# A decoder trunk on eight cores: three Blocks become one, the sparse branch's first steps are reordered, six splittings change engine, and the output bank is zeroed two steps later

## The chip, the cores and the metric

The kernel runs on the 8 cores of one Trainium2 chip, two dies of four. Core c computes the 128 output tokens of block c. The cores do not exchange data. The metric is the device time in microseconds of the slowest core.

## What is computed

One layer of a hybrid decoder, batch 1, 1024 tokens, width 1024, all in float32:

```python
h = _rms(x, ln_mix_g[l])
proj = h @ w_in[l]
o_gla = _gla(gq, gk, gv, ga, gr, ...)          # chunked linear attention, 4 heads of 128
o_sb = _stick_breaking(sq, sk, sv)             # 4 heads of 128, all keys before the query
o_nsa = _nsa(nq, nkc, nvc, nks, nvs, ...)      # 8 heads of 64: compressed, selected, window
g_a, g_b, g_c = jnp.split(jax.nn.sigmoid(mgate), N_BRANCHES, axis=-1)
merged = (g_a * (o_gla @ w_br_gla[l]) + g_b * (o_sb @ w_br_sb[l]) + g_c * (o_nsa @ w_br_nsa[l]))
x = x + merged @ w_out[l]
h = _rms(x, ln_mlp_g[l])
x = x + jnp.square(jax.nn.relu(h @ w_up[l])) @ w_down[l]
```

In the sparse branch (`_nsa`) each query attends to 63 compressed keys, to a window of 512 keys and to 8 selected blocks of 64 keys. The blocks are chosen by the summed compressed probabilities. In the stick-breaking branch (the stick branch from here) the weight of a key depends on the sum over all later keys, so its key blocks are walked one after the other with a running sum.

## The kernel before

**Weights.** All large weights stream from HBM in slots of 512 KB (a tile `stage`, 128x1024 float32). Each slot is split into two fp32r parts, a high part `wh` (line 267 on ScalarE, line 265 on GpSimd) and a low part `wl = stage - wh` (line 279, on VectorE or GpSimd). A product then takes three matmuls per 128x128 block (wh x hH, wh x hL, wl x hH). The smallest piece is a *product unit*, six matmuls of 512 columns at line 302. There are three pairs wh/wl at first, and seven from the middle of the sparse branch on. A pair is free again when the products of its slot are done (`w_used`), a stage when its low part is made (`w_low`).

**The stages of the program.** Each stage has one instruction list per engine, written out by hand.

- `project_keys_values_decays` is a Block of its own. It makes the keys, values and decays and the projections of the own tokens.
- `gla_and_compression` is a second Block: linear attention, the compressed keys, the key projection of the stick branch (its products fill TensorE) and the splitting of the sparse branch's keys and queries.
- `sparse_attention`, `stick_breaking` and `merge_and_mlp` share a third Block. Inside a Block an engine goes from one list to the next with one branch. Between two Blocks all five engines meet at a barrier.

The semaphores of the first Block are cleared by SyncE in the second (`clear(sp, used)`, 61 instructions) and used again in the third, which is why the order rows below show names such as `xt_in7` for waits of the sparse branch.

**The sparse branch** has 17 units (N = 17, one compressed, then window and selected in turn) and 19 steps s. In step s TensorE makes the scores of unit s, some product units that only fill (value projection SV, then SQ and two merge gates), turns the probabilities of unit s-1 (`turn`) and makes the output of unit s-2. Unit 0 is the compressed one: VectorE adds the bias (line 1639), takes the maximum (1641 to 1643), ScalarE makes the exponentials (1609), and `cmp_normal` on VectorE (1669 to 1675) normalises and multiplies by the gate `grev`. The first turn of TensorE (line 1479) waits for that. VectorE starts this chain only after `wait_ge(g_ok, 1)`, that is when ScalarE has copied the gates which TensorE turned at line 1516:

```python
if s == 0:
    for x_ in todo[:2]:
        product_unit(pe, *x_, hH, hL)
    pe.matmul(bank[TURN][:, 0:24], const("flip"), gatef[:, :], ...).then_inc(g_turned, 1)
    scores(s)
    for x_ in todo[2:]:
        product_unit(pe, *x_, hH, hL)
```

Seventeen slots are split here from `late` on. ScalarE makes their high parts in steps given by `highs[s]`, GpSimd all their low parts.

**The stick branch** has 8 key blocks and 11 steps. ScalarE takes the scores out and makes exponential and logarithm, VectorE makes the softplus (line 1892, and 1896 for the first block), its two parts (1902, 1904) and the argument (1909), TensorE adds the running sums into bank R (1794, 1795, 1803, 1804). In step 0 VectorE also makes `oNL` (line 1921), the low part of the sparse branch's output, out of bank 6 (`OUT`). TensorE zeroes that bank (line 1816) at the start of step 1, after `wait_ge(sparse_low, 1)`. `values(s - 3)` first adds into it in step 3.

**Merge and MLP** stream the rest of the slots.

Of the kernel before, what the change touches and what calls it, by code (L numbers as in the profile page):

```python
# [13 lines left out]
P = 128  # L14
ALU = mybir.AluOpType
# [9 lines left out]
S = 1024  # L25
# [55 lines left out]
def build(nc, x, w, out):  # L81
    ctx = ExitStack()
    with ctx:
# [414 lines left out]
        def project_keys_values_decays():  # L498
# [48 lines left out]
            with nc.Block() as block:  # L547
                @block.sync
                def _(sp):
                    def column_tiles(first, last):  # L550
                        for k in range(first, last):
                            sp.dma_start(xt[k][:, :], w["xt"][k * P:(k + 1) * P, :]).then_inc(xt_in[k], 16)

                    def slots_in(first, last):
                        for s in todo[first:last]:
                            load(sp, s)

                    def first_layer(n):
                        if n < 2:
                            sp.wait_ge(cum_out, GH)  # L560
                        else:
                            sp.wait_ge(w1_used, n - 1)
                        src = w["nsa_wk1"] if n < CHUNKS else w["nsa_wv1"]
                        c = 4 * (n % CHUNKS)
                        sp.dma_start(w1[n % 2][:, :, :], src[:, c:c + 4, :]).then_inc(w1_in[n % 2], 16)

                    first, half = slots[0], KVA.ncols
                    sp.dma_start(run(first)[:, 0:half], KVA.src(0)[:, 0:half]).then_inc(first_slot_in, 16)
                    sp.dma_start(gT[:, :], w["ln_mix_g"]).then_inc(gain_in, 16)
                    sp.dma_start(xt[0][:, 0:HALF], w["xt"][0:P, 0:HALF]).then_inc(first_tokens_in, 16)  # L570
                    sp.dma_start(xt[0][:, HALF:S], w["xt"][0:P, HALF:S]).then_inc(xt_in[0], 16)
                    sp.dma_start(run(first)[:, half:2 * half], KVA.src(0)[:, half:2 * half]).then_inc(w_loaded[first.stage], 16)
                    column_tiles(1, 2)
                    slots_in(1, 2)
                    column_tiles(2, 4)
                    slots_in(2, 3)
                    column_tiles(4, 6)
                    slots_in(3, 4)
                    column_tiles(6, KT)
                    slots_in(4, 5)  # L580
                    sp.dma_start(cst[:, :], w["cst"]).then_inc(const_in, 16)
                    sp.dma_start(wa2_in[:, :], w["gla_w_a2"]).then_inc(small, 16)
                    sp.dma_start(ba[:, :], w["gla_b_a"]).then_inc(small, 16)
                    slots_in(5, 7)
                    for dst, src in ((gnorm, "gla_norm_g"), (qgain, "nsa_q_norm_g"), (kgain, "nsa_k_norm_g")):
                        sp.dma_start(dst[:, :], w[src].partition_broadcast(P)).then_inc(gains_in, 16)
                    sp.dma_start(causal[:, :], w["causal"]).then_inc(gains_in, 16)
                    for i, src in enumerate(("nsa_pe_k", "nsa_pe_v")):
                        sp.dma_start(pe2[i][:, :], w[src]).then_inc(pe_in, 16)
                    sp.dma_start(relb[0:NBUCKET, :], w["rel_bias"]).then_inc(rel_in, 16)  # L590
                    sp.dma_start(onehot[:, :], w["onehot"]).then_inc(rel_in, 16)
                    slots_in(7, 10)
                    sp.wait_ge(kcv_ok, 2)
# [1699 lines left out]
```

## Time and profile before

| | |
|---|---|
| time, median of 3 runs | 534.65 us (534.29 to 551.81) |
| the profiled execution | 533.82 us |
| its span, slowest core (core 7) | 532.0 us (cores 528.8 to 532.0) |
| TensorE busy | 510.3 us, 96% of the span |
| VectorE busy | 345.2 us, 65% |
| ScalarE busy | 305.7 us, 57% |
| GpSimd busy | 109.1 us, 21% |
| mean granted TensorE clock | 0.996 to 1.000 on the eight cores |

The profiled execution took 1.8 us more than its longest span, for what lies before the first and after the last instruction. All times of the trace below are counted from the start of the span of core 7 unless another core is named. The end of a matmul is modelled: successive matmuls of 512 columns start 0.23 us apart and are drawn 0.39 us long, so gaps of TensorE are best measured from start to start.

### The profile page before, as it was taken

Reading aid. Unit: us, or ns where it says so; the run is one execution under the profiler, and the core shown is the slowest. Engines: PE = TensorE matmul, PEld = TensorE weight load, DVE = VectorE, ACT = ScalarE, POOL = GpSimd, SP = SyncE. Lnnn points to the kernel's source line nnn. Section 1 sums busy time; section 2 is a strip of 40 time slices with the busy share of each in tenths; the row PEclk is TensorE's granted clock in tenths of the full one; section 3 lists DMA queues with packets and bytes.
Section 4 is the critical chain, followed back from the end, with each engine's and each line's share of the span. In section 5 each row is a group of like instructions: output and inputs, shape, how many; then the busy total and the mean of one; then the engine's idle time right before and its main releaser. Section 6 shows DMA issues by size and latency. Waiting matters only on the chain.

```text
span 532.0 us, 6958 instructions; the slowest of 8 cores (528.8 to 532.0 us)
## 1 busy us (share of the span) xinstructions
PE 510.3 (96%) x2613; PEld 420.1 (79%) x2613; DVE 345.2 (65%) x439; ACT 305.7 (57%) x442; POOL 109.1 (21%) x56
## 2 busy tenths in 40 slices
PE   2999999999999999988999999998989999999997
PEld 2998876677887888766888888886878677788886
DVE  3956799534133903927453465629788899998893
ACT  4925896645110233322253457796998678988881
POOL 1000000000000936654453017982000000000000
PEclk9999999999999999999999999999999999999999
DMA  7970745979330521223052218868979999999931
GB/s 217 328 225 4 171 178 158 290 202 261 128 107 14 149 79 45 99 76 143 1 157 80 81 39 250 276 193 263 333 231 304 343 336 330 337 337 326 335 116 41
DMA packets 30893, 100.89 MB, mean 190 GB/s; under 512 B 5819, under 2 KB 6331, under 8 KB 30860
## 3 DMA queue, kind: packets, MB, share of 16 engines
q1 hardware_dynamic: 30860, 100.45, 59.5%
q8 instruction: 21, 0.34, 0.3%
q14 instruction: 12, 0.10, 0.1%
HBM read 98.79 MB, written 0.60 MB: 187 GB/s over the span
## 4 chain that ended last, share of the span: by engine, by line
PE 42%; ACT 6%; DVE 6%; issue 2%; DVEq 0%; ACTq 0%
PE bank L302 29%; PE bank L1498 3%; ACT wh L267 3%; PE bank L1483 2%; PE bank L318 1%; PE bank L1455 1%; DVE sspH L1902 1%; PE bank L1459 1%; DVE ssp L1892 1%; DVE wl L279 1%; PE bank L2026 1%; DVE sspL L1904 1%; DVE ssp L1896 1%; DVE sB L1672 1%; PE bank L1729 1%
## 5 line engine op out<-in xcount | busy, mean ns | idle before, releaser
L279 DVE TENSOR_TENSOR wl<-stage,wh 128x1024 fp32r<-128x1024 f32 (+1 forms) x123 | 145.0, 1214 | 45.8 <-ACT wh L267 44.9
L267 ACT CAST wh<-stage 128x1024 fp32r<-128x1024 f32 (+1 forms) x140 | 141.9, 1047 | 51.2 <-PE bank L302 51.1
L302 PE MATMUL bank<-wh,hH 128*128 128x512 f32 (+2 forms) x272 | 107.2, 394 | 10.5 <-DVE hL L881 9.4
L302 PE MATMUL bank<-wl,hH 128*128 128x512 f32 (+2 forms) x272 | 103.6, 381 | 0.0
L302 PE MATMUL bank<-wh,hL 128*128 128x512 f32 (+2 forms) x272 | 103.5, 380 | 0.0
L279 POOL TENSOR_TENSOR wl<-stage,wh 128x1024 fp32r<-128x1024 f32 x32 | 78.2, 2459 | 32.9 <-ACT wh L267 31.7
L265 POOL TENSOR_TENSOR wh<-stage,one 128x1024 fp32r<-128x1024 f32 x15 | 29.1, 1938 | 220.2 <-POOLq L547 169.6
L302 PEld LDWEIGHTS bank<-wh,hH 128*128 128x128 f32 x272 | 52.0, 191 | 22.6 <-issue 13.6
L302 PEld LDWEIGHTS bank<-wl,hH 128*128 128x128 f32 x272 | 51.9, 191 | 9.0
L302 PEld LDWEIGHTS bank<-wh,hL 128*128 128x128 f32 x272 | 52.1, 192 | 7.7 <-issue 0.2
L302 PE MATMUL bank<-hH,wh 128*128 128x512 f32 x128 | 51.5, 402 | 0.0
L302 PE MATMUL bank<-hH,wl 128*128 128x512 f32 x128 | 50.0, 390 | 0.0
L302 PE MATMUL bank<-hL,wh 128*128 128x512 f32 x128 | 49.9, 390 | 0.0
L1586 ACT COPY pT<-bank 128x512 f32<-128x512 f32 (+2 forms) x34 | 17.3, 509 | 50.0 <-PE bank L1483 41.1
L302 PEld LDWEIGHTS bank<-hH,wh 128*128 128x128 f32 x128 | 24.0, 188 | 5.6 <-issue 0.7
L302 PEld LDWEIGHTS bank<-hH,wl 128*128 128x128 f32 x128 | 24.0, 188 | 5.2
L302 PEld LDWEIGHTS bank<-hL,wh 128*128 128x128 f32 x128 | 24.1, 188 | 4.5
L1652 DVE TENSOR_TENSOR sB<-bank,table 128x512 f32<-128x512 f32 (+1 forms) x32 | 17.4, 585 | 14.7 <-PE bank L1463 8.3
L302 PE MATMUL bank<-wh,h2H 128*128 128x512 f32 x64 | 25.9, 405 | 0.1
L1702 DVE SCALAR_TENSOR_TENSOR acc<-bank,small,acc 128x64 f32<-128x64 f32 x16 | 4.5, 284 | 32.2 <-PE bank L1498 32.1
L302 PE MATMUL bank<-wl,h2H 128*128 128x512 f32 x64 | 25.1, 392 | 0.0
L302 PE MATMUL bank<-wh,uH 128*128 128x512 f32 x64 | 25.0, 391 | 0.0
(316 smaller groups left out, 855.6 us busy)
## 6 DMA issues: line engine op xcount, KB each, us to landing
stage<-w_up SPq DMA_DIRECT2D x32, 512.0 KB, 15.3
stage<-w_down SPq DMA_DIRECT2D x32, 512.0 KB, 18.5
stage<-w_mg SPq DMA_DIRECT2D x24, 512.0 KB, 5.2
stage<-w_gv SPq DMA_DIRECT2D x8, 512.0 KB, 11.8
stage<-w_gk SPq DMA_DIRECT2D x8, 512.0 KB, 8.9
stage<-w_sk SPq DMA_DIRECT2D x8, 512.0 KB, 5.5
stage<-w_sv SPq DMA_DIRECT2D x8, 512.0 KB, 3.7
table<-bias_rev SPq DMA_DIRECT2D x8, 512.0 KB, 4.6
```

The costliest lines, as they stand in the source:

```text
L265: ins = eng.tensor_tensor(dst, src, with_dim(with_dim(one[:, 0], 1, 2), 2, n), ALU.mult)
L267: ins = eng.copy(dst, src)
L279: eng.tensor_tensor(WL[x_.part][:, :, 0:n], staged(x_), WH[x_.part][:, :, 0:n].bitcast(F32), ALU.subtract).then_inc(w_low[x_.part], 1)
L302: last = pe.matmul(dst, lhs, rhs, start=(j == 0 and n == 0), stop=(j == g.nslots - 1 and n == 5))
L318: last = pe.matmul(bank[b][:, :], x32[:, 2 * j + kk, :], staged(x_)[:, kk, :], start=(j == 0 and kk == 0), stop=(j == g.nslots - 1 and kk ...
L1455: pe.matmul(dst, qS[:, h, :], kH[br][:, cols], start=True, stop=False)
L1459: last = pe.matmul(dst, qP[:, h % (NH // 2), :], kL[0][0:64 + NSEL, cols], start=False, stop=True)
L1483: last = pe.transpose(b[:, i * P:(i + 1) * P], sB[u % 2][:, (a + i) * P:(a + i + 1) * P], const("ident"))
L1498: last = pe.matmul(dst, pT[u % 2][:, i, :], kv[:, t0 + i, c0:c0 + ND], start=(i == 0), stop=(i == n - 1))
L1586: act.copy(pT[u % 2][0:k, a:a + m, :], b[0:k, 0:m * P].rearrange("p (j c) -> p j c", j=m)).then_inc(t_out, 1)
L1652: dve.tensor_tensor(sB[u % 2][:, a * P:(a + m) * P], bank[SCORES[n % 2]][:, 0:m * P], table[h % 2][:, (t0 + a) * P:(t0 + a + m) * P], ALU. ...
L1672: link(dve.tensor_tensor(head_view, head_view, with_dim(csm[:, :], 2, NCMP), ALU.mult))
```

## The change

1. There is one Block for the whole program. Both barriers are gone. Where the second barrier stood, SyncE now clears the semaphores after its wait for `o_full` and then issues the load of `expandf`; TensorE, ScalarE, VectorE and GpSimd each begin the sparse branch with `wait_ge(ex_in, 16)`, which that load fulfils. The compressed scores also wait for `output_low` and `queries_low`, and ScalarE for `queries_low` 1. Where the first barrier stood there is no wait: the semaphores of the data order the engines.
2. In sparse step 0 TensorE makes one product unit instead of two ahead of the compressed scores, and turns the gates after them. In step 1 all four product units stand ahead of the first turn, and the scores of unit 2 between the two turns. ScalarE's first three copies stand in another order.
3. ScalarE makes one high part a step earlier. The low parts of six slots, which GpSimd made, are made by VectorE at the end of steps 17 and 18.
4. In the stick branch `oNL` is made in step 1, after the argument, and the bank is zeroed in step 3.

Without the changes of indentation the diff reads:

```diff
@@ project_keys_values_decays, and the same in gla_and_compression @@
-            with nc.Block() as block:
@@ gla_and_compression, sync @@
-                    clear(sp, used)
                     sp.wait_ge(o_full, 1)
+                clear(sp, used)
                     sp.dma_start(expandf[:, :], w["expand"]).then_inc(ex_in, 16)
...
-            give_back(used)
+            return used, ol, q_low
@@ sparse_attention @@
+            highs[N].append(highs[N + 1].pop(0))
+            lows_here = {N: highs[N - 1], N + 1: highs[N] + highs[N + 1]}
+            by_vector = lows_here[N] + lows_here[N + 1]
...
             @block.gpsimd
             def _(pool):
+                pool.wait_ge(ex_in, 16)
                 for s in block_slots("nsa", "gla", SPLITS_AHEAD):
                     if s < late:
                         high(pool, s)
+                    if s not in by_vector:
                     low(pool, s)
...
             def _(pe):
+                pe.wait_ge(ex_in, 16)
...
                         if kind == "cmp":
+                            pe.wait_ge(output_low, 1)
+                            pe.wait_ge(queries_low, 2)
...
                     if s == 0:
-                        for x_ in todo[:2]:
+                        for x_ in todo[:1]:
                             product_unit(pe, *x_, hH, hL)
-                        pe.matmul(bank[TURN][:, 0:24], const("flip"), gatef[:, :], ...).then_inc(g_turned, 1)
                         scores(s)
-                        for x_ in todo[2:]:
+                        pe.matmul(bank[TURN][:, 0:24], const("flip"), gatef[:, :], ...).then_inc(g_turned, 1)
+                        for x_ in todo[1:]:
                             product_unit(pe, *x_, hH, hL)
                         continue
                     if s == 1:
                         scores(s)
-                        for x_ in todo[:3]:
+                        for x_ in todo:
                             product_unit(pe, *x_, hH, hL)
                         turn(turn_of[0, 0])
-                        for x_ in todo[3:]:
-                            product_unit(pe, *x_, hH, hL)
+                        scores(s + 1)
                         turn(turn_of[0, 1])
                         continue
...
-                    if s < N:
+                    if 2 < s < N:
                         scores(s)
...
             def _(act):
+                act.wait_ge(ex_in, 16)
...
-                act.wait_ge(g_turned, 1)
-                act.copy(grev[:, :], bank[TURN][:, 0:24]).then_inc(g_ok, 1)
-                high_halves(0)
-                act.wait_ge(ex_in, 16)
                 act.copy(kL[0][64:64 + NSEL, :], expandf[:, :]).then_inc(ex_ok, 1)
+                act.wait_ge(queries_low, 1)
+                high_halves(0)
+                act.wait_ge(g_turned, 1)
+                act.copy(grev[:, :], bank[TURN][:, 0:24]).then_inc(g_ok, 1)
...
             def _(dve):
+                dve.wait_ge(ex_in, 16)
...
                     if s >= 2:
                         add_output(s - 2)
+                    for s_ in lows_here.get(s, ()):
+                        low(dve, s_)
@@ stick_breaking, tensor and vector @@
                     if s == 1:
-                        pe.wait_ge(sparse_low, 1)
-                        zero(OUT)
                         pe.wait_ge(fixed, 2)
...
+                    if s == 3:
+                        pe.wait_ge(sparse_low, 1)
+                        zero(OUT)
                     if s >= 3:
                         values(s - 3)
...
-                    if s == 0:
+                    if 1 <= s < N + 1:
+                        argument(s - 1)
+                    if s == 1:
                         dve.wait_ge(sparse_high, 1)
                         dve.tensor_tensor(oN[1]..., sparse_out, oN[0]..., ALU.subtract).then_inc(sparse_low, 1)
-                    if 1 <= s < N + 1:
-                        argument(s - 1)
@@ build @@
-        project_keys_values_decays()
-        gla_and_compression()
         with nc.Block() as block:
+            project_keys_values_decays(block)
+            used, output_low, queries_low = gla_and_compression(block)
+            give_back(used)
```

What this does to the instructions is shown at three places. The names in the rows are tiles; what stands in brackets is the semaphore that the row waits for.

TensorE where the first Block ended. `gqt` holds the own queries, `gk` the keys of the linear attention. Before:

```order
L302 MATMUL bank<-hH,wl_71 128x512
L547 UNCONDITIONAL_BRANCH
L1090 UNCONDITIONAL_BRANCH [waits barrier_Pool_Activation_PE_DVE_SP_release]
L1174 MATMUL bank<-cst,gqt 128x128 x4
L1096 MATMUL bank<-cst,gk 128x128 x8
L302 MATMUL bank<-hH,wh_72 128x512 [waits bank_emptied0,w_low2]
```

And after:

```order
L302 MATMUL bank<-hH,wl_71 128x512
L1088 UNCONDITIONAL_BRANCH
L1172 MATMUL bank<-cst,gqt 128x128 x4
L1094 MATMUL bank<-cst,gk 128x128 x8
L302 MATMUL bank<-hH,wh_72 128x512 [waits bank_emptied0,w_low2]
```

The barrier's wait and one branch are gone; the next thing that TensorE waits for is a bank and a low part, as before.

TensorE around the first turns of the sparse branch, sparse step 1. L1479 (L1486 after) turns the compressed probabilities in `sB`, L1455 to L1463 (L1462 to L1470) are scores of a window unit. Before:

```order
L302 MATMUL bank<-wl_73,hH 128x512
L1479 MATMUL bank<-cst,sB_2339 63x128 [waits xt_in7,d_gates]
L1479 MATMUL bank<-cst,sB_2339 63x128 x3
L302 MATMUL bank<-wh_72,hH 128x512
L302 MATMUL bank<-wh_72,hL 128x512
L302 MATMUL bank<-wl_73,hH 128x512
L302 MATMUL bank<-wh_72,hH 128x512
L302 MATMUL bank<-wh_72,hL 128x512
L302 MATMUL bank<-wl_73,hH 128x512
L1479 MATMUL bank<-cst,sB_2339 63x128 [waits xt_in7,gains_in]
L1479 MATMUL bank<-cst,sB_2339 63x128 x3
L1455 MATMUL bank<-kwH,qS 128x512 [waits xt_in3]
```

And after:

```order
L302 MATMUL bank<-wl_73,hH 128x512
L1486 MATMUL bank<-cst,sB_2305 63x128 [waits xt_in7,d_gates]
L1486 MATMUL bank<-cst,sB_2305 63x128 x3
L1462 MATMUL bank<-kwH,qS 128x512 [waits xt_in3]
L1468 MATMUL bank<-kwL,qS 128x512
L1470 MATMUL bank<-windowb,identb 128x512
L1462 MATMUL bank<-kwH,qS 128x128 [waits xt_in3]
L1468 MATMUL bank<-kwL,qS 128x128
L1486 MATMUL bank<-cst,sB_2305 63x128 [waits xt_in7,gains_in]
L1486 MATMUL bank<-cst,sB_2305 63x128 x3
L302 MATMUL bank<-wh_68,hH 128x512 [waits w_low0]
```

The product unit that stood between the turns is now ahead of them, and the next unit's scores have its place.

VectorE where the sparse branch ends and the stick branch begins. L1702 (L1711 after) adds a unit's output to `acc`. Before:

```order
L1702 SCALAR_TENSOR_TENSOR acc<-bank,small_2353,acc 128x64 [waits first_tokens,first_slot,n1_low]
L1702 SCALAR_TENSOR_TENSOR acc<-bank,small_2353,acc 128x64 [waits first_tokens,first_slot]
L1886 UNCONDITIONAL_BRANCH
L1892 SCALAR_TENSOR_TENSOR ssp_3790<-sa_3796,se_3788 128x512 [waits b_a_full,b_ga_turned]
L1896 TENSOR_TENSOR ssp_3790<-ssp_3790,cst 128x512 [waits b_abs]
L1902 CAST sspH_3794<-ssp_3790 128x512 [waits b_min]
L1904 TENSOR_TENSOR sspL_3792<-ssp_3790,sspH_3794 128x512 [waits b_eminus]
L1921 TENSOR_TENSOR oNL<-bank,oNH 128x512 [waits rel_put]
```

And after:

```order
L1711 SCALAR_TENSOR_TENSOR acc<-bank,small_2319,acc 128x64 [waits first_tokens,first_slot,n1_low]
L279 TENSOR_TENSOR wl_80<-stage_64,wh_79 128x1024 [waits w_high4]
L279 TENSOR_TENSOR wl_82<-stage_65,wh_81 128x1024 [waits w_high5]
L1711 SCALAR_TENSOR_TENSOR acc<-bank,small_2319,acc 128x64 [waits first_tokens,first_slot]
L279 TENSOR_TENSOR wl_84<-stage_66,wh_83 128x1024 [waits w_high6]
L279 TENSOR_TENSOR wl_69<-stage_67,wh_68 128x1024 [waits w_high0]
L279 TENSOR_TENSOR wl_71<-stage_74,wh_70 128x1024 [waits w_high1]
L279 TENSOR_TENSOR wl_73<-stage_75,wh_72 128x1024 [waits w_high2]
L1898 UNCONDITIONAL_BRANCH
L1904 SCALAR_TENSOR_TENSOR ssp_3762<-sa_3768,se_3760 128x512 [waits b_a_full,b_ga_turned]
L1908 TENSOR_TENSOR ssp_3762<-ssp_3762,cst 128x512 [waits b_abs]
```

Six low parts now stand on VectorE, two before and four after its last output; `oNL` comes eleven instructions behind the branch, after the argument (L1921) and the second block's parts.

## Rows read from the trace of the kernel before

**Rows 1.** The page: busy time, share of the span and instructions of TensorE

```profile
PE 510.3 (96%) x2613; PEld 420.1 (79%) x2613; DVE 345.2 (65%) x439; ACT 305.7 (57%) x442; POOL 109.1 (21%) x56
```

**Rows 2.** Spans and mean granted clock of two cores

```profile
core 3: 531.2 us, clock 1.000
...
core 7: 532.0 us, clock 0.997
```

**Rows 3.** Waits of TensorE: line, releaser, us in total, times, longest

```profile
PE bank L1803 <- DVE sa L1909: 2.4, 4, 1.1
```

**Rows 4.** Timeline at the first barrier: start, us, engine, line, what [idle before]

```profile
170.61 0.39 PE L302 MATMUL bank<-hH,wl 128*128 128x512 f32 x1
...
172.05 0.63 PE L1174 MATMUL bank<-cst,gqt 128*128 128x128 f32 x4 [1.05 <-PEq L547]
```

**Rows 5.** Timeline at the second barrier

```profile
234.92 0.39 PE L302 MATMUL bank<-hH,wl 128*128 128x512 f32 x1
235.35 0.59 ACT L1210 COPY sk<-bank 128x512 f32<-128x512 f32 x1 [0.79 <-PE bank L302]
...
236.39 0.47 PE L302 MATMUL bank<-wh,hH 128*128 128x512 f32 x1 [1.08 <-PEq L1068]
```

**Rows 6.** The load of expandf: timeline of SyncE, and time to landing

```profile
222.21 0.34 SPq L1080 DMA_DIRECT2D expandf<-expand  x1
```

```profile
DMA to landing us min/median/max: 2.8/2.8/2.8
```

**Rows 7.** Timeline of the compressed unit's chain, steps 0 and 1

```profile
239.24 0.30 PE L1516 MATMUL bank<-gatef,cst 128*128 128x24 f32 x2
...
241.67 0.68 DVE L1639 TENSOR_TENSOR sB<-bank,cbias 128x504 f32<-128x504 f32 x1 [5.26 <-PE bank L1450]
...
246.43 2.40 POOL L279 TENSOR_TENSOR wl<-stage,wh 128x1024 fp32r<-128x1024 f32 x1
...
246.65 2.72 DVE L1672 TENSOR_TENSOR sB<-sB,small 128x504 f32<-128x504 f32 x1
...
248.93 0.39 PE L302 MATMUL bank<-wl,hH 128*128 128x512 f32 x1
...
251.26 0.62 PE L1479 MATMUL bank<-cst,sB 128*63 128x128 f32 x4 [1.95 <-DVE sB L1675]
...
255.37 0.40 PE L1461 MATMUL bank<-kwL,qS 128*128 128x512 f32 x1
```

**Rows 8.** Windows of core 7 behind that turn: busy us, granted clock, DMA

```profile
251.30:255.30 4.00, 4.00 (x15) 3.31 (x16) 1.44 (x3) 1.52 (x4) 0.76 (x1) 0.57 0.12 48
```

**Rows 9.** Timeline of core 0 from the same turn to the same matmul

```profile
249.56 0.62 PE L1479 MATMUL bank<-cst,sB 128*63 128x128 f32 x4 [1.95 <-DVE sB L1675]
...
252.07 0.40 PE L1461 MATMUL bank<-kwL,qS 128*128 128x512 f32 x1
```

**Rows 10.** Timeline where the stick branch begins

```profile
352.55 10.36 POOL L279 TENSOR_TENSOR wl<-stage,wh 128x1024 fp32r<-128x1024 f32 x4
...
353.09 0.28 DVE L1702 SCALAR_TENSOR_TENSOR acc<-bank,small,acc 128x64 f32<-128x64 f32 x1 [3.62 <-PE bank L1498]
...
357.87 2.77 DVE L1896 TENSOR_TENSOR ssp<-ssp,cst 128x512 f32<-128x512 f32 x1
...
362.47 0.39 PE L302 MATMUL bank<-wl,hH 128*128 128x512 f32 x1
...
363.83 0.68 DVE L1921 TENSOR_TENSOR oNL<-bank,oNH 128x512 fp32r<-128x512 f32 x1
...
364.57 0.39 PE L1816 MATMUL bank<-zerob 128*128 128x512 bf16 x1 [1.72 <-DVE oNL L1921]
...
366.35 0.69 ACT L1846 ACTIVATE sa<-bank,rtok 128x512 f32<-128x512 f32 x1 [3.52 <-PE bank L1729]
```

**Rows 11.** The page: the low parts on VectorE, busy us, mean ns of one

```profile
L279 DVE TENSOR_TENSOR wl<-stage,wh 128x1024 fp32r<-128x1024 f32 (+1 forms) x123 | 145.0, 1214 | 45.8 <-ACT wh L267 44.9
```

**Rows 12.** The chain that ended last, sparse step 3: start, us, what

```profile
265.81 1.38 PE bank L302 x6
```

More of the change, by code:

```diff
@@ L545, in kv_width @@
                 return KVA.where[t][1] - CMP_W
-            with nc.Block() as block:
[L548 to L558, printed above, removed]
+            @block.sync
@@ L569, in _ @@
[L569 to L586, printed above, removed]
@@ L1344, in gla_and_compression, with score @@
-            give_back(used)
-        def sparse_attention(block):
+                        last = pe.matmul(bank[7][:, hs], ktok[t % 2][:, hs], gv[:, t, hs], start=False, stop=True,
+                                         skip_group_check=True)
+                    last.then_inc(kv_full, 1)
+                def score():
+                    pe.wait_ge(qd_ok, 1)
+                    for h in range(GH):
+                        last = pe.matmul(bank[4][:, h * P:(h + 1) * P], gk[:, h, own_cols], qd[:, h, :], start=True, stop=True)
+                    last.then_inc(sc_full, 1)
@@ new lines, in output @@
+                def output():
+                    pe.wait_ge(sc_out, 1)
+                    pe.wait_ge(st_ok, 1)
+                    pe.wait_ge(kt_out, OWN)
+                    for h in range(GH):
+                        hs = slice(h * P, (h + 1) * P)
+                        pe.matmul(bank[5][:, hs], sTm[:, h, :], gv[:, OWN, hs], start=True, stop=False)
+                        last = pe.matmul(bank[5][:, hs], qd[:, h, :], St[:, h, :], start=False, stop=True)
+                    last.then_inc(o_full, 1)
@@ new lines, in queries_turned @@
+                def queries_turned(n):
+                    pe.wait_ge(kl, 2 * (n + 3))
+                    pe.wait_ge(nq_ok, 2)
+                    for i in range(4):
+                        h = 4 * n + i
+                        last = pe.matmul(bank[6 + n][0:64, i * P:(i + 1) * P], nq[:, h * ND:(h + 1) * ND], const("flip"),
+                                         start=True, stop=True)
+                    last.then_inc(nq_turned, 1)
+                for h in range(GH):
+                    last = pe.transpose(bank[4][:, h * P:(h + 1) * P], gqt[:, h * P:(h + 1) * P], const("ident"))
@@ new lines, in _ @@
+                last.then_inc(q_turned, 1)
+                keys_turned(0)
+                keys_turned(1)
+                chain_steps = {2: hidden_turned, 4: compressed, 8: output, 10: compressed_turned, 14: output_turned}
+                for n in range(16):
+                    for i in (2 * (n % 2), 2 * (n % 2) + 1):
+                        product_unit(pe, SK[n // 8], n // 2 % 4, i, hH, hL)
+                    if n == 0:
+                        score()
+                        pe.wait_ge(hx_ok, 1)
+                        pe.matmul(bank[7][:, :], zerob[:, :], with_dim(zerob[:, :], 1, 4), start=True, stop=True)
+                    if n < OWN:
+                        update(n)
+                        if n + 2 < OWN:
+                            keys_turned(n + 2)
+                    if n in chain_steps:
+                        chain_steps[n]()
+                    if 9 <= n < 13:
+                        select_keys_turned(n - 9)
+                    elif 13 <= n < 15:
+                        queries_turned(n - 13)
```

1326 lines of the change are left out of this document (652 added, 674 removed).

## The prediction

> **What bounds the kernel now.** I read the page first: TensorE is busy 510.3 of 532.0 us [rows 1]. A gain can only come from its idle time, or from time in which its clock is low. Next I read the list of what TensorE waits for, and each wait's surroundings in the timeline. Beside the wait for the first tokens, which the change does not touch, five places are left. Two are the barriers: 1.05 and 1.08 us idle [rows 4, 5]. The third is the first turn of the sparse branch, 1.95 us for VectorE's chain of the compressed unit [rows 7]. The fourth is the zero of bank 6 in the stick branch, 1.72 us for `oNL` [rows 10]. The fifth, four short waits for the argument (2.4 us), comes later in the stick branch [rows 3], and the change leaves that order alone. The other four are what the change aims at.
>
> Behind the third wait there is a second loss. On core 7 the granted clock is 0.57 over the 4 us after it [rows 8], which means mostly the lower level, 1.2 instead of 2.4 GHz. Core 0 has the same wait of 1.95 us and no slow stretch after it [rows 9]. From the start of the turn to the matmul L1461 core 7 takes 255.37 - 251.26 = 4.11 us [rows 7] and core 0 takes 252.07 - 249.56 = 2.51 us [rows 9]: the low clock costs 1.60 us, on some cores only.
>
> **The barriers.** Matmuls of a product start 0.23 us apart (1.38 us for a unit of six [rows 12]). At the first barrier the last starts at 170.61, so the next instruction could start at 170.84; it starts at 172.05 [rows 4]: 1.21 us. At the second, 234.92 + 0.23 = 235.15 against 236.39 [rows 5]: 1.24 us. What is late next? At the first place TensorE needs nothing that is not ready, as the banks of the transposes are other ones. GpSimd, which the barrier also held, starts its slots of the second stage earlier, so no low part is later than before. At the second place the new wait is for `expandf`. Queued behind it are whole instruction lists of four engines, so a late load would stop all. Its issue stands at 222.21 and it lands 2.8 us later [rows 6], at 225.0, which leaves 10.1 us before 235.15. The 61 clears lay ahead of that issue before too and still do; only the wait for `o_full` has moved past them, and it ends long before. ScalarE's last copy of `sk` (235.35 to 235.94 [rows 5]) frees bank 3. The units now use it last in step 0, about 3 units and the scores later. So I take 1.21 and 1.24; the bounds are 0 (another wait takes the barrier's place) and these. The remaining branch has no row of its own; the join of sparse and stick branch, which has one too, shows no idle time of TensorE.
>
> The Trainium skill prices a branch: "Advanced Engine Details and Errata", Control Flow Timing, gives about 51 ns for one that is always taken. By it the two places would give 0.05 us less each. No run here shows it.
>
> **The first turn.** I count from the first matmul of step 0 (before: 236.39). TensorE arrives at the turn at 248.93 + 0.23 = 249.16, that is at 12.77, and starts it at 251.26, at 14.87 [rows 7]: 2.10 us lost from start to start. VectorE's chain begins with L1639 at 241.67, at 5.28, and from there to the start of the turn it takes 9.59. After the change the scores stand one unit (1.38) and the gates' matmul (under 0.30, I take 0.14, its distance to the next matmul) earlier, so the chain can start at 3.76. It must wait for `g_ok`, though, which now comes after the scores: one small matmul and a ScalarE copy, 0.2 us more. The turn is then ready at 3.96 + 9.59 = 13.55. TensorE arrives one unit later than before, at 12.77 + 1.38 = 14.15. The wait is gone with 0.6 us to spare, and then 2.10 us are won, and the 1.60 of the low clock where there was one. Between the turns, the five score matmuls of unit 2 cover ScalarE's copy (0.59 us for one of 128x512 [rows 5]); they need VectorE's additions of unit 1, which start right behind the chain. The block choice shifts with them.
>
> The spare 0.6 us depends on GpSimd. L1672 takes 2.72 us beside GpSimd's L279 (246.43 to 248.83) [rows 7] and ends when that ends, plus its own 0.5; L1639, of the same size, takes 0.68 [rows 7]. The chain starts 1.3 us earlier against GpSimd, which follows TensorE, so it can fall behind another of its operations. Bounds of the remaining wait: 0, and 2.4 (one more operation of GpSimd, [rows 7]) less 0.6 = 1.8. I take 0, since following the chain instruction by instruction puts L1672 behind GpSimd's next high part and L1675 behind the low part, and both end before 14.15.
>
> That is a rule of the Trainium skill too ("SBUF — State Buffer", SBUF: two separate sides): a VectorE operation with two SBUF inputs and a GpSimd operation that reads SBUF exclude each other for the whole instruction. The rows agree.
>
> **The six low parts.** On VectorE one takes 1.21 us on the mean [rows 11], and GpSimd needs 2.4 [rows 7]. Six are 7.3 us. Two lie in step 17, a step earlier, and four behind the output at 353.09, before which VectorE had been idle 3.62 us [rows 10]: 353.4 + 4.9 = 358.3. The softplus, which started 0.9 us ahead of L1896 (357.87 [rows 10]), at 356.95, is now 1.3 us late. But GpSimd's run of four low parts, 352.55 to 362.9, is gone, and with it the blocking: L1896 took 2.77 us [rows 10] against 0.68 for its like, L1921 [rows 10]. L1892, L1896, L1902, L1904 without it are about 2.5 us, so the first two parts are ready at 360.8; TensorE asks for them at 362.7. TensorE's own need of the six parts comes with each later product unit, all after 356. Cost: 0, cover 1.9 us.
>
> **The zero.** TensorE is done with step 0's products at 362.47 + 0.23 = 362.70 and starts the zero at 364.57 [rows 10]: 1.87 us. What comes next is the sum over the first parts (ready at 360.8) and the scores for which ScalarE waits 3.52 us [rows 10], so ScalarE moves with TensorE. `oNL` is made two steps before its new use. I take 1.87; the bounds are 0 (the chain over ScalarE and VectorE gives it back) and 2.3.
>
> **The later stages** hold no fixed time: the loads are released by low parts and products, so they shift as a whole.
>
> **The sum.** On every core: 1.21 + 1.24 + 2.10 + 1.87 = 6.42 us, and 1.60 more where the clock fell. Core 7 goes from 532.0 to 524.0, core 3, which had no low clock, from 531.2 to 524.8 [rows 2]. Core 3 is then the slowest, so the metric gains 7.2 us, not 8.0. The profiled execution, 1.8 us above its span, would be 526.6. Its 533.82 stands 0.8 below the median of 534.65, so the median becomes 534.65 - 7.2 = 527.45, about 527.5. I take a change of 2% (10.7 us) as about what a measurement of this kernel can tell from no change.
>
> **The rivals.**
>
> *A. The first turn still waits.* GpSimd catches one more operation of the chain. For it: L1672's 2.72 us and the thin 0.6 us. Against it: the order that I find above. Price 1.8 us, with a low clock behind it 3.4: 529.3 to 530.9.
>
> This is what the lock of the Trainium skill ("SBUF — State Buffer", SBUF: two separate sides) would do if the operations met less luckily.
>
> *B. Another wait takes the place of the barriers or of the zero.* For it: ScalarE is the busiest engine of the stick branch beside TensorE, and the four argument waits [rows 3] show that chain near its limit. Against it: its wait of 3.52 us. Price 1.2 to 1.9 us: 528.7 to 529.4.
>
> *C. More is won.* Without GpSimd's blocking, the argument waits shrink as well: 2.4 us [rows 3], 525.1. Beyond that, faster by over 2%, a further source would be needed.
>
> *D. Slower than before: the new wait for `expandf` stops four engines.* It decides from the point where the load lands after 235.15, 10.1 us later than now [rows 6], and makes the whole slower when it is 10.1 + 7.2 = 17.3 us late. At 20 us late the time is 537. SyncE reaches it only after six loads that wait for low parts of GpSimd. Against it: these come earlier now, not later.
>
> *E. The change does nothing:* the engines meet anyway. Then 534.7. Nothing in the rows speaks for it.
>
> **How the numbers follow.** Forecast 0.56, A 0.16, B 0.12, C 0.10, D 0.03, E 0.03. The range must leave out no more than 2 in 10; from C's 525.1 to A's upper end it is 525.0 to 531.0, which leaves out D, E and the part of C beyond 2%. Faster by over 2% means under 524.0: 0.05, half of C. Slower by over 2% means over 545: 0.02. Within 2%: 0.93.
>
> **What the profile after would show.** No barrier wait on TensorE, and both seams about 0.25 us from start to start. No wait before L1486, and a clock of 1.00 on all cores between 235 and 260. VectorE's L1908 near 0.7 us, no GpSimd work after 350. No wait at the zero. The argument waits still there, 2.4 us. TensorE's busy time nearly unchanged, with the span near 525. I am wrong if a wait of TensorE above 0.5 us stands at a new line, or if ScalarE or VectorE fills the stick branch so that the 1.87 us come back as argument waits.

## The result and the profile after

The changed kernel takes 526.49 us (the median of three executions, 526.15 to 527.85) where the kernel before takes 534.5 us. Compared on one chip, the ratio is 0.9855, with a 95% interval of 0.9832 to 0.9878: faster by 1.2 to 1.7%, and so within the 2% that count as no change. The prediction was 527.5 us, in a range of 525.0 to 531.0, and "within 2%" had 0.93. Executions in which a die ran at a lower clock for a long stretch are left out of these numbers (three of the six of the changed kernel, 543 to 598 us), and where an experiment has only such executions, its other cores are read, or what lies ahead of that stretch.

The page of the profiled execution (526.15 us; the span of its slowest core is 524.1 us) gives the busy times. They answer to [rows 1]:

```profile
PE 508.5 (97%) x2609; PEld 419.2 (80%) x2613; DVE 342.4 (65%) x445; ACT 305.4 (58%) x442; POOL 92.9 (18%) x50
```

TensorE does the same work in 508.5 us instead of 510.3 (the trace lacks four matmul records; the weight loads, PEld, are 2613 in both). The 1.8 us are the low clock of [rows 8] mostly. GpSimd has six instructions fewer and VectorE six more, as the change says, and yet VectorE's busy time is 2.8 us less: six low parts cost it 7 us (the page has x129 and 152.0 us now, where [rows 11] has x123 and 145.0), and its other work lost more than that. Two groups account for it, summed by tile from the traces of cores 7 (before) and 2 (after). The first key block's multiplication by the mask (L1896) and the casts of the stick branch take 4.2 us less; of these the prediction spoke. Five operations on `hu` and `nsq` in the second stage take 4.9 us less, and in the kernel with the Block alone too; of these it did not speak.

The list of TensorE's waits (line, releaser, us in total, times, longest) is the shortest account of the change:

```profile
PE bank L302 <- DVE hL L880: 7.3, 1, 7.3
PE bank L1814 <- DVE sa L1921: 1.9, 2, 1.1
...
PE bank L302 <- DVE h2L L2171: 0.2, 1, 0.2
```

The first is the wait for the first tokens. Of the five places of before, the two barriers, the first turn and the zero have no line any more. The argument's wait is 1.9 us in two pieces; it was 2.4 us in four [rows 3]. The list leaves out the shortest waits, since a matmul is drawn longer than it takes. A wait of 0.2 us for `h2L`, in the MLP, is new.

The first seam, in the timeline of core 2 (start, us, engine, line, what):

```profile
171.19 0.39 PE L302 MATMUL bank<-hH,wl 128*128 128x512 f32 x1
...
171.42 0.60 PE L1172 MATMUL bank<-cst,gqt 128*128 128x128 f32 x4
```

It is 0.23 us from start to start; it was 1.44 us [rows 4]. The second seam:

```profile
234.23 0.39 PE L302 MATMUL bank<-hH,wl 128*128 128x512 f32 x1
234.46 0.39 PE L302 MATMUL bank<-wh,hH 128*128 128x512 f32 x1
```

Here it is 0.23 us as well, where [rows 5] has 1.47. The chain of the compressed unit and the first turn, on the same core:

```profile
238.44 0.68 DVE L1648 TENSOR_TENSOR sB<-bank,cbias 128x504 f32<-128x504 f32 x1 [5.25 <-ACT grev L1603]
...
242.16 0.17 DVE L1679 TENSOR_SCALAR small<-small 128x8 f32<-128x8 f32 x1
...
242.60 2.31 DVE L1681 TENSOR_TENSOR sB<-sB,small 128x504 f32<-128x504 f32 x1
...
246.06 1.66 DVE L1684 TENSOR_TENSOR sB<-sB,grev 128x504 f32<-128x504 f32 x1
```

```profile
244.45 2.73 POOL L279 TENSOR_TENSOR wl<-stage,wh 128x1024 fp32r<-128x1024 f32 x1
```

```profile
248.31 0.39 PE L302 MATMUL bank<-wl,hH 128*128 128x512 f32 x1
248.54 0.60 PE L1486 MATMUL bank<-cst,sB 128*63 128x128 f32 x4
```

L1681 is the old L1672. It is still blocked, now by GpSimd's high part (242.48 to 244.37), and L1684 by the low part behind it. The chain ends at 246.06 + 1.66 = 247.72 and TensorE turns at 248.54, directly behind its products: 0.8 us to spare, where 0.6 was forecast. On core 7, which had the clock of 0.57 in [rows 8], the four us behind the turn now read (busy us, then granted clock, DMA share, GB/s):

```profile
247.40:251.40 4.00, 4.00 (x24) 3.31 (x23) 2.75 (x6) 1.90 (x4) 3.62 (x2) 1.00 0.29 112
```

The start of the stick branch on core 2, to be held against [rows 10]:

```profile
347.56 4.62 DVE L279 TENSOR_TENSOR wl<-stage,wh 128x1024 fp32r<-128x1024 f32 x4
352.09 0.68 DVE L1904 SCALAR_TENSOR_TENSOR ssp<-sa,se 128x512 f32<-128x512 f32 x1
352.81 0.69 DVE L1908 TENSOR_TENSOR ssp<-ssp,cst 128x512 f32<-128x512 f32 x1
353.54 0.43 DVE L1914 CAST sspH<-ssp 128x512 fp32r<-128x512 f32 x1
354.00 0.69 DVE L1916 TENSOR_TENSOR sspL<-ssp,sspH 128x512 fp32r<-128x512 f32 x1
```

```profile
356.96 0.39 PE L1805 MATMUL bank<-sspH,striR 128*128 128x512 f32 x1
```

VectorE does four of the six low parts in 4.6 us and then makes the first parts without a stop: L1908, the old L1896, takes 0.69 us instead of 2.77. They are ready at 354.7 and TensorE reads them at 356.96, without a wait.

**Stage by stage.** Spans don't tell small gains apart, since the time up to the first seam differs from core to core and from execution to execution (168.95 to 171.07 us in the kernel before, 169.52 to 171.19 in the changed one). So I count every core's time from its last product matmul ahead of the first seam (170.61 in [rows 4]), start to start. The columns are the first turn of the sparse branch, the turn of the block choice, the first sums of the stick branch, its last argument matmul, and the last matmul of all:

```
                        first turn  choice   sums   argument   last
before, core 3             80.63    93.30   192.41   224.11   356.30
before, core 7             80.65    94.93   194.06   225.75   357.87
after, core 0              77.36    88.62   185.78   216.88   349.26
order alone, core 0        79.94    91.20   190.30   221.99   354.09
Block alone, core 2        78.01    90.69   189.82   221.52   353.65
low parts alone, core 0    80.63    93.35   190.55   221.82   353.96
zero alone, core 1         80.67    93.39   191.88   223.59   355.73
GpSimd holds, core 0       78.54    91.24   190.34   222.04   354.16
zero back, core 0          77.36    88.59   185.79   217.08   349.42
low parts back, core 0     77.34    88.60   187.09   218.80   350.94
slot to step 5, core 0     77.35    88.58   185.73   216.20   348.56
slot to step 7, core 0     77.33    88.57   185.72   216.02   348.24
changed again, core 0      77.36    88.60   185.75   216.86   349.18
```

The cores of one kernel agree in these within 0.15 us, apart from the step of 1.6 us of the low clock (cores 3 and 7 of before). From before (core 3) to after the gain is 4.68 us at the block choice, 6.63 at the sums, 7.23 at the last argument and 7.04 at the end. Against a core with the low clock it is 8.61.

### The profile page after: what moved, and what is told of

It reads as the page before. It is cut to its first block, busy times and chain, and to the rows that moved or that the text cites. A ratio compares the mean times of both kernels' runs of the same rounds, so it can differ in the third digit from the quotient of the medians.

```text
span 524.1 us, 6933 instructions; the slowest of 8 cores (522.3 to 524.1 us)
## 1 busy us (share of the span) xinstructions
PE 508.5 (97%) x2609; PEld 419.2 (80%) x2613; DVE 342.4 (65%) x445; ACT 305.4 (58%) x442; POOL 92.9 (18%) x50
## 4 chain that ended last, share of the span: by engine, by line
PE 84%; DVE 6%; ACT 5%; DMA 2%; issue 2%; SPq 1%; DVEq 0%; ACTq 0%
PE bank L302 62%; PE bank L1505 4%; PE bank L634 3%; PE bank L1490 2%; DMA xt<-xt 2%; ACT wh L267 2%; PE bank L1462 1%; PE bank L318 1%; PE bank L1101 1%; PE bank L1740 1%; DVE wl L279 1%; PE bank L1466 1%; PE bank L2038 1%; PE bank L1094 1%; DVE o L1324 1%
## 5 line engine op out<-in xcount | busy, mean ns | idle before, releaser
L279 DVE TENSOR_TENSOR wl<-stage,wh 128x1024 fp32r<-128x1024 f32 (+1 forms) x129 | 152.0, 1214 | 46.8 <-ACT wh L267 46.0
L279 POOL TENSOR_TENSOR wl<-stage,wh 128x1024 fp32r<-128x1024 f32 x26 | 62.5, 2416 | 31.3 <-ACT wh L267 30.1
L1505 PE MATMUL bank<-kv,pT 128*128 128x64 f32 x208 | 25.0, 271 | 0.0
```

The costliest lines, as they stand in the source:

```text
L279: eng.tensor_tensor(WL[x_.part][:, :, 0:n], staged(x_), WH[x_.part][:, :, 0:n].bitcast(F32), ALU.subtract).then_inc(w_low[x_.part], 1)
L1505: last = pe.matmul(dst, pT[u % 2][:, i, :], kv[:, t0 + i, c0:c0 + ND], start=(i == 0), stop=(i == n - 1))
```

## The experiments

**Each part alone.** Four kernels have one part of the change each.

*The one Block alone.* The changed kernel without its other parts:

```diff
-                        for x_ in todo[:1]:
+                        for x_ in todo[:2]:
                             product_unit(pe, *x_, hH, hL)
+                        pe.wait_ge(output_low, 1)
+                        pe.wait_ge(queries_low, 2)
+                        pe.matmul(bank[TURN][:, 0:24], const("flip"), gatef[:, :], start=True, stop=True).then_inc(g_turned, 1)
                         scores(s)
-                        pe.matmul(bank[TURN][:, 0:24], const("flip"), gatef[:, :], start=True, stop=True).then_inc(g_turned, 1)
...
```

Step 1, ScalarE's first copies, GpSimd's low parts, the zero and `oNL` go back in the same way.

> The one Block alone: the other three parts of the change are undone. The two waits for the output's and the queries' low parts stand one matmul earlier, ahead of the gates' matmul, since that one writes the bank that they free. My theory (a barrier costs what TensorE stands idle there, and each part of the change pays by itself): both seams about 0.24 us from start to start, the first turn still waits 1.95 us and the zero 1.7 us, and every core is 2.45 us shorter than before. Rival (the engines meet anyway, the wait only moves to the next place): the first turn's wait grows by what the second seam gives, and the cores gain 1.2 us or less.

Measured: 2.65 us less on core 2. The seams are gone, and the first turn (here L1482) and the zero (L1824) wait as before:

```profile
PE bank L1811 <- DVE sa L1917: 2.4, 4, 1.1
PE bank L1482 <- DVE sB L1683: 1.9, 1, 1.9
PE bank L1824 <- DVE oNL L1929: 1.7, 1, 1.7
```

The barriers pay without the other parts, and the rival (the wait moves to the next place) falls: the first turn comes 2.62 us earlier and waits as long as before. The 0.2 us above the expected 2.45 are partly the pipeline: behind the second barrier TensorE's second matmul starts 0.31 us after the first (236.82 and 237.13 us in the kernel before, core 3), not 0.23 us.

*The order alone*, in the kernel before:

```diff
-                        for x_ in todo[:2]:
+                        for x_ in todo[:1]:
                             product_unit(pe, *x_, hH, hL)
+                        scores(s)
                         pe.matmul(bank[TURN][:, 0:24], const("flip"), gatef[:, :], start=True, stop=True).then_inc(g_turned, 1)
-                        scores(s)
...
-                        for x_ in todo[:3]:
+                        for x_ in todo:
                             product_unit(pe, *x_, hH, hL)
                         turn(turn_of[0, 0])
-                        for x_ in todo[3:]:
-                            product_unit(pe, *x_, hH, hL)
+                        scores(s + 1)
                         turn(turn_of[0, 1])
...
```

ScalarE's first copies stand in the new order too.

> The kernel before with the new order of steps 0 and 1 alone (one unit instead of two ahead of the first scores, all units ahead of the first turn, unit 2's scores between the turns, the gates' matmul after the scores, ScalarE's first copies reordered). My theory: no wait at the first turn, 2.10 us shorter on every core, 1.6 us more on the cores that had the low clock there, no low clock on any core between 245 and 262 us. Rival (the wait moves on: unit 1's additions or the turn's copy are late instead): a new wait of 1 to 2 us behind the first turn, and a gain of less than 1 us.

Measured: 2.10 us less at the block choice and 2.21 at the end. The choice stands at 91.18 to 91.24 on all eight cores, so none has the low clock there. The rival falls: no new wait behind the turn.

*The low parts alone:*

```diff
+            highs[N].append(highs[N + 1].pop(0))
+            lows_here = {N: highs[N - 1], N + 1: highs[N] + highs[N + 1]}
+            by_vector = lows_here[N] + lows_here[N + 1]
...
-                    low(pool, s)
+                    if s not in by_vector:
+                        low(pool, s)
...
+                    for s_ in lows_here.get(s, ()):
+                        low(dve, s_)
```

> The kernel before with the six last low parts of the sparse branch on VectorE alone (and one high part a step earlier on ScalarE). My theory (the zero waits because GpSimd's four low parts block VectorE): VectorE's second subtraction of the first parts takes 0.7 us instead of 2.77, the low part of the sparse output is made by 361.5, ahead of TensorE at 362.7, and the wait at the zero is gone by this part alone: 1.9 us shorter on every core, although the zero still stands at step 1. Rival (the zero's place is what counts; VectorE, with 4.9 us of low parts ahead, only begins later): the wait at the zero stays 1.5 us or more.

Measured: 1.86 us less at the sums, 2.34 at the end. The timeline of VectorE on core 0, and then of TensorE:

```profile
356.61 0.69 DVE L1902 TENSOR_TENSOR ssp<-ssp,cst 128x512 f32<-128x512 f32 x1
...
358.41 0.68 DVE L1927 TENSOR_TENSOR oNL<-bank,oNH 128x512 fp32r<-128x512 f32 x1
```

```profile
360.76 0.39 PE L1822 MATMUL bank<-zerob 128*128 128x512 bf16 x1
```

`oNL` is made 1.7 us ahead of the zero, although the zero still stands at step 1. So the wait of 1.72 us [rows 10] was made by GpSimd's work beside VectorE, and the low parts alone take it away. The other 0.48 us are argument waits mostly. The list has 2.2 us in three instead of 2.4 in four. Counted from start to start over the seven places where TensorE adds an argument's first parts, the lateness against a pitch of 0.23 us falls from 3.39 to 2.94 us: the one at step 1 is gone.

*The zero alone:*

```diff
-                        pe.wait_ge(sparse_low, 1)
-                        zero(OUT)
                         pe.wait_ge(fixed, 2)
...
+                    if s == 3:
+                        pe.wait_ge(sparse_low, 1)
+                        zero(OUT)
```

> The kernel before with the zero of the output bank and the sparse output's low part two steps and one step later alone. If the blocking by GpSimd is the cause, the first sums now wait for their own first parts, which VectorE makes beside GpSimd's low parts and has ready near 363.9: a new wait of about 1.2 us in place of 1.72, and 0.65 us gained. If the zero's place was the loss, no wait comes in its stead and the gain is 1.87 us.

Measured: 0.53 us less at the sums and 0.57 at the end. The timeline of VectorE on core 1, of GpSimd, and of TensorE:

```profile
355.38 2.77 DVE L1897 TENSOR_TENSOR ssp<-ssp,cst 128x512 f32<-128x512 f32 x1
358.18 2.52 DVE L1903 CAST sspH<-ssp 128x512 fp32r<-128x512 f32 x1
```

```profile
345.41 15.01 POOL L279 TENSOR_TENSOR wl<-stage,wh 128x1024 fp32r<-128x1024 f32 x6 [1.91 <-ACT wh L267]
```

```profile
361.57 0.47 PE L1794 MATMUL bank<-sspH,striR 128*128 128x512 f32 x1 [1.17 <-DVE sspL L1905]
```

With the zero out of the way TensorE waits for the next thing that VectorE makes late. The wait of 1.2 us came as expected. It is rival B of the prediction, a wait in the place of the zero's, and only the low parts keep it out of the changed kernel.

**Is it GpSimd, or the chain's own length?** The kernel before, TensorE's order untouched, with one wait more on GpSimd:

```diff
-                for s in block_slots("nsa", "gla", SPLITS_AHEAD):
+                for n, s in enumerate(block_slots("nsa", "gla", SPLITS_AHEAD)):
+                    if n == 1:
+                        pool.wait_ge(cmp_p, 1)
```

> The kernel before with one wait more on GpSimd: it starts its second slot of the sparse branch only when VectorE's chain of the compressed unit is done (cmp_p). TensorE's order is the old one. My theory (the first turn is late because GpSimd's high and low part block VectorE's chain): L1670 takes 0.17 us instead of 0.99 and L1672 0.68 us instead of 2.72, the turn is ready near 248.1, ahead of TensorE at 249.16; the wait of 1.95 us, and with it the low clock behind it on some cores, are gone: 2.10 us (3.7 us) shorter, without any change of order on TensorE. Rival (the chain itself is too long, GpSimd only lies beside it): the wait stays 1 us or more. A third outcome is possible: GpSimd's low part, 3.6 us later, is now late for TensorE; then a wait for it takes the place.

Measured: 2.09 us less at the first turn and 2.14 at the end; no core has the low clock there. VectorE's chain, core 0:

```profile
246.43 0.17 DVE L1672 TENSOR_SCALAR small<-small 128x8 f32<-128x8 f32 x1
...
246.87 0.69 DVE L1674 TENSOR_TENSOR sB<-sB,small 128x504 f32<-128x504 f32 x1
...
248.69 0.68 DVE L1677 TENSOR_TENSOR sB<-sB,grev 128x504 f32<-128x504 f32 x1
```

```profile
249.45 1.89 POOL L265 TENSOR_TENSOR wh<-stage,one 128x1024 fp32r<-128x1024 f32 x1 [7.79 <-DVE sB L1677]
```

GpSimd starts its slot 4 us later (77.8 us in the count by stage, where it was 73.9) and TensorE has no new wait. One wait on an engine that had time gains what the new order of three engines gains (2.14 against 2.21 us). The wait at the first turn [rows 7] was the blocking; the new order doesn't remove the blocking but gives the blocked chain the time that it needs. Whether a wait on GpSimd could also stand in for the six moved low parts was not run.

**One part undone in the changed kernel.** First the zero, back at step 1, with `oNL` at step 0 (the diff above, reversed):

> The changed kernel with its fourth part undone: the zero of the output bank is at step 1 again and the sparse output's low part at step 0. After the third run above, where the low parts alone took the wait at the zero away, my theory is now that the zero's later place gains nothing more: the same time as the changed kernel on every core, within 0.2 us, no wait at the zero. The rival is the theory on record, by which the zero's place carries the 1.87 us: 1 us or more longer.

Measured: nothing at the sums (185.79), 0.20 us more at the last argument and 0.16 at the end. The zero's move, which the prediction priced at 1.87 us, is worth 0.2 us beside the low parts. The 0.2 us are the zero's own matmul (its pitch is 0.23 us): at step 1 TensorE has no wait that it could fill, at step 3 it stands ahead of one, which is 0.35 us long in this kernel and 0.13 us in the changed one (core 0). Then the low parts, back on GpSimd:

> The changed kernel with its third part undone: the six low parts are GpSimd's again. My theory: GpSimd works beside VectorE's first parts of the stick branch again, TensorE waits about 1.2 us for the first sums (as in the fourth run), and the argument waits grow back from 1.9 to about 2.4 us: 1.7 us longer than the changed kernel. Rival (the zero's later place alone is enough once the branch starts elsewhere): within 0.3 us of the changed kernel.

Measured: 1.31 us more at the sums and 1.68 at the end. TensorE's waits on core 0:

```profile
PE bank L1808 <- DVE sa L1915: 1.9, 3, 1.1
...
PE bank L1799 <- DVE sspL L1910: 1.2, 1, 1.2
```

The wait of 1.2 us is the one of the zero's own experiment. The argument waits are still 1.9 us, though 2.4 was expected, while the stretch from the sums to the last argument is 0.6 us longer (218.80 - 187.09 = 31.71 against 216.88 - 185.78 = 31.10). Most of that lies in waits too short for the list. The first matmul of the argument at step 2 follows the last product here, and then in the changed kernel:

```profile
366.75 0.39 PE L302 MATMUL bank<-wl,hH 128*128 128x512 f32 x1
367.12 0.50 PE L1808 MATMUL bank<-sspH,sstrictR 128*128 128x512 f32 x1
```

```profile
364.69 0.39 PE L302 MATMUL bank<-wl,hH 128*128 128x512 f32 x1
364.92 0.39 PE L1814 MATMUL bank<-sspH,sstrictR 128*128 128x512 f32 x1
```

It is 0.37 us against 0.23, and neither is drawn as idle time. Counted so over the seven places, the lateness is 3.18 us here and 2.73 us in the changed kernel.

**A better spread of the products.** The argument waits that are left stand at steps 5 and 7, while ScalarE waits for TensorE's scores at step 1 (1.40 us). Two kernels move one slot of the merge's products (six matmuls, 1.38 us), the first as

```diff
-            IN_STEP = [3, 2, 2, 1, 1, 1, 1, 1, 3, 3, 2]
+            IN_STEP = [3, 1, 2, 1, 1, 2, 1, 1, 3, 3, 2]
```

> The changed kernel with one slot of the merge's products moved from step 1 to step 5 of the stick branch (first eight steps 3, 1, 2, 1, 1, 2, 1, 1 instead of 3, 2, 2, 1, 1, 1, 1, 1). If the argument waits of 0.81 and 1.08 us at steps 5 and 7 come of an uneven spread (ScalarE waits for TensorE's scores for 1.40 us at step 1, and TensorE for the argument later), both shrink and 0.5 to 1.5 us are gained. If the chain over the two engines sets the pace at every step, the same wait stands earlier and the time is the same.

Measured: 0.68 us less at the last argument, 0.70 at the end. The wait at step 5 is gone, the one at step 7 did not shrink (1.11 us). The second has 3, 1, 2, 1, 1, 1, 1, 2 in the first eight steps:

> The changed kernel with one slot of the merge's products moved from step 1 to step 7 of the stick branch (first eight steps 3, 1, 2, 1, 1, 1, 1, 2). In the run with the slot at step 5 the only argument wait left is 1.11 us at step 7, where no scores follow; ScalarE and VectorE run at a period of 4.4 us, TensorE with one slot at 4.1 us. So the slot (1.38 us) fills the wait at step 7, and two waits of 0.1 to 0.2 us come at steps 5 and 6: 0.7 us less than with the slot at step 5, 1.4 us less than the changed kernel, a profiled time near 524.8. Rival (a step of one slot is too short for the chain): the wait of 0.8 us at step 5 comes back and the gain on the changed kernel is 0.7 us or less.

Measured: 1.02 us less than the changed kernel at the end, where 1.4 was expected. The wait at step 7 is gone and the one at step 5 did not come back, but the one at step 6 is 0.46 us (core 4), not 0.1 to 0.2:

```profile
381.80 0.50 PE L1814 MATMUL bank<-sspH,sstrictR 128*128 128x512 f32 x1 [0.46 <-DVE sa L1921]
```

It was run with the changed kernel on the same chip:

> The changed kernel once more, on the same chip as the run with the slot at step 7: 526.2 to 526.9 us and a ratio to the kernel before of 0.985 to 0.987.

The slot at step 7: median 525.77 us of five executions, ratio to the kernel before 0.9834 (0.9804 to 0.9864). The changed kernel: 526.91 us of four, ratio 0.9853 (0.9830 to 0.9877). The intervals overlap, but the count by stage is 0.94 us shorter on core 0 and 0.98 on core 4. This is the fastest version, by 1 us.

## Why the prediction came out right, and where it did not

**The barriers** (1.21 + 1.24): 2.65 us alone at the end, 2.62 at the first turn, with the pipeline's 0.08 behind each standstill that the sum left out. No other wait took their place. **The late load of `expandf`** (rival D) didn't occur: its issue stands at 221.54 (core 2), it lands 3.2 us later, and the seam is at 234.46.

**The first turn** (2.10): 2.10 at the block choice. The mechanism held, the blocking instruction by instruction too, and rival A, one more operation of GpSimd, did not occur, with 0.8 us to spare. The order is not a cure for the blocking but a cover for it, as the held GpSimd shows.

**The low clock** (1.60, on some cores): 1.57 between cores 3 and 7 of before, and gone.

**The six low parts** (0) and **the zero** (1.87): the two together are 1.95 at the sums, but the attribution was wrong. The prediction booked the 1.87 us under the zero's later place and nothing under the low parts. The runs give the low parts alone 1.86 us, the zero alone 0.53 to 0.57, and beside each other the zero only 0.2. That the term still held in the sum is luck: both edits stand in the change, so it did not matter which of them ended the wait. The prediction had the row for it: it wrote that the first parts would be ready early because GpSimd is quiet, and did not ask when `oNL`, made by the same engine behind them, would be ready by that alone.

**The argument waits** (0 in the sum, rival C): the step that was mis-sized. The prediction gave 0 because "the change leaves that order alone". That was not quite so, as the zero now stands ahead of the argument of step 3, and 0.60 us were won from the sums to the last argument, 0.43 of them with the low parts alone. Counted from start to start, the lateness at these places is 3.39 us before, 2.94 with the low parts alone, 3.16 with the zero alone and 2.73 in the changed kernel. Rival C named this gain, for the blocking; it came in part only. The prediction expected the waits "still there, 2.4 us" in the list and they are 1.9. **Rival B** took none of the gain in the changed kernel.

**What was given back:** from the last argument's 7.23 us to 7.04 at the end. The gain is 7.27 us up to the last transposes ahead of the MLP and 7.03 from the MLP's first product on, and TensorE has a wait of 0.2 us for `h2L` there that the kernel before has not. The prediction had these stages "shift as a whole"; that is 0.2 us too much.

**The sum:** 6.42 us on every core was forecast, 7.04 measured. The metric was to gain 7.2 us, as a core without the low clock would then be the slowest; it gained 8.0 (534.5 to 526.5), between the 7.0 us of such a core and the 8.6 us of one with the low clock. Which core is slowest is set by the time up to the first seam as well. The wait for the first tokens in it is 6.5 to 10.4 us (core 1 of the kernel with the low parts back, core 1 of the changed kernel run again), and a second wait near 19 us comes on some cores. So only the ratio and the count by stage are firm.

## What to carry to other kernels

When an engine waits for a chain, look first at the length of the chain's instructions against their likes elsewhere; where one is three times as long, find what the neighbour engine does in that time, and try to move or hold that work before the waiting engine's order is rewritten. When several edits meet at one wait, ask of each whether it ends the wait alone: a second edit at the same place has little left to gain, here 0.2 us. Where a chain over two engines sets the pace, put the waiting engine's other work where it waits, here one slot of products at step 7, the last place with such a wait.

## What the runs showed of the hardware

Beside GpSimd's tensor operations not only VectorE's operations of two inputs are long, but not all of one input are. A cast of 128x512 (L1903 in the kernel with the zero alone) took 2.52 us, and 0.43 us without GpSimd (L1914 above). In the kernel before, on core 7, a reduction of 128x504 and a tensor_scalar of 128x8 met GpSimd's high part:

```profile
244.46 1.89 POOL L265 TENSOR_TENSOR wh<-stage,one 128x1024 fp32r<-128x1024 f32 x1 [3.82 <-PE bank L302]
...
244.67 0.68 DVE L1669 TENSOR_REDUCE small<-sB 128x8 f32<-128x504 f32 x1 [0.69 <-ACT sB L1609]
...
245.39 0.99 DVE L1670 TENSOR_SCALAR small<-small 128x8 f32<-128x8 f32 x1
```

The reduction ran inside it in 0.68 us, as long as with GpSimd held (L1671 there). The tensor_scalar took 0.99 us and ended when it ended, where it took 0.17 us with GpSimd held (L1672 above). The Trainium skill ("SBUF — State Buffer", SBUF: two separate sides) names VectorE's two-port performance modes beside the operations with two SBUF inputs, and whichever engine starts first as the one that keeps the other out. The rows fit the latter: GpSimd's low part took 2.73 us where it met L1681, against 2.4 us elsewhere. In which mode the cast and the tensor_scalar ran no row shows. The prediction had thought of VectorE's side and of two inputs alone.

The low clock followed the standstill of 1.95 us on 19 of 32 cores (4 of 8 before, 5 with the Block alone, 6 with the low parts alone, 4 with the zero alone), and came at that place on none of the 64 cores in the other eight profiles, which lack the standstill. It followed two other standstills, near 19 us: 2.17 us on core 2 of the kernel with the order alone (granted clock 0.69 in the 4 us behind it) and 2.00 us on core 3 of the one with the low parts back (0.67). Standstills of 1.05, 1.08 and 1.72 us in the kernel before had none behind them, nor had one of 1.71 us near 19 us on core 0 of the changed kernel run again (1.00). Why some cores fall and others don't stays open.
